# Reordered S5 steps and set-up, a split row-norm statistic, and later turns in a two-layer mixer and ConvFFN kernel

**Profile.** How to read it: one execution, slowest core, us unless ns; L and a number is a source line. 1 busy time by engine, 2 the same in 40 slices (tenths; PEclk the granted TensorE clock), 3 DMA queues, 4 the chain that set the end, 5 groups by cost and what they waited for, 6 DMA issues and landing times.

```text
span 1796.0 us, 30616 instructions; the slowest of 8 cores (1777.6 to 1796.0 us)
## 1 busy us (share of the span) xinstructions
PE 1541.2 (86%) x9325; PEld 817.9 (46%) x9325; DVE 1032.5 (57%) x2100; ACT 878.8 (49%) x2161; POOL 87.7 (5%) x186
## 2 busy tenths in 40 slices
PE   4878666699999976789999769999987866799997
PEld 2545354244444432244444336665444422566643
DVE  7466673766645314866654666774433467577644
ACT  2655134565533315865541256664342377666521
POOL 2010010000000000000000000000000000000000
PEclk9989767899999988899999889999998988899999
DMA  8330126176720374066662345667227720476381
GB/s 156 48 56 1 37 33 186 22 140 118 136 48 1 82 173 104 1 119 133 114 143 82 135 85 94 119 118 48 9 68 159 161 70 4 87 140 115 49 44 61
DMA packets 57704, 157.10 MB, mean 87 GB/s; under 512 B 23355, under 2 KB 23611, under 8 KB 47977
## 3 DMA queue, kind: packets, MB, share of 16 engines
q0 software_dynamic: 17888, 93.89, 30.6%
q1 hardware_dynamic: 39657, 61.26, 15.0%
HBM read 231.43 MB, written 18.07 MB: 139 GB/s over the span
## 4 chain that ended last, share of the span: by engine, by line
PE 67%; DMA 10%; DVE 9%; issue 7%; ACT 5%; SPq 1%; DVEq 0%; POOL 0%; ACTq 0%; POOLq 0%
PE bank L981 18%; PE bank L962 17%; PE bank L957 16%; DMA arena<-gsd 3%; PE bank L1185 2%; DMA gsd<-arena 2%; PE bank L909 2%; DVE arena L819 2%; PE bank L1625 2%; PE bank L1159 2%; DMA arena<-xp 1%; PE bank L1164 1%; PE bank L1657 1%; PE bank L1675 1%; DMA arena<-cfc 1%
## 5 line engine op out<-in xcount | busy, mean ns | idle before, releaser
L957 PE MATMUL bank<-arena 128*128 128x512 bf16 (+2 forms) x1760 | 345.8, 340 | 3.5 <-ACT arena L771 1.9
L962 PE MATMUL bank<-arena 128*128 128x512 bf16 (+2 forms) x1760 | 345.7, 340 | 1.9 <-DVE arena L1049 1.9
L981 PE MATMUL bank<-arena 128*128 128x512 bf16 (+1 forms) x1496 | 326.2, 379 | 0.0
L1057 DVE SCALAR_TENSOR_TENSOR arena<-arena 128x512 f32<-128x512 f32 (+2 forms) x220 | 141.8, 645 | 193.4 <-ACT arena L1023 192.4
L962 PEld LDWEIGHTS bank<-arena 128*128 128x128 bf16 x1760 | 172.9, 98 | 139.2 <-issue 5.8
L957 PEld LDWEIGHTS bank<-arena 128*128 128x128 bf16 x1760 | 172.2, 98 | 139.1 <-issue 6.7
L981 PEld LDWEIGHTS bank<-arena 128*128 128x128 bf16 (+1 forms) x1496 | 145.2, 97 | 173.4 <-issue 0.4
L1018 ACT COPY arena<-bank 128x512 f32<-128x512 f32 (+2 forms) x220 | 110.5, 502 | 225.5 <-PE bank L957 225.2
L795 DVE SCALAR_TENSOR_TENSOR arena<-arena,bank 128x512 f32<-128x512 f32 (+1 forms) x136 | 91.1, 686 | 194.0 <-PE bank L981 168.3
L783 ACT ACTIVATE bank<-arena 128x512 f32<-128x512 f32 (+1 forms) x136 | 81.2, 597 | 173.8 <-DVE arena L816 107.6
L1023 ACT ACTIVATE arena<-bank,arena 128x512 f32<-128x512 f32 (+2 forms) x220 | 155.0, 704 | 0.0
(11 more groups left out here) (256 smaller groups left out, 1754.3 us busy)
## 6 DMA issues: line engine op xcount, KB each, us to landing
arena<-w_gu POOLq DMA_DIRECT2D x44, 1024.0 KB, 10.2
arena<-w_dn POOLq DMA_DIRECT2D x44, 512.0 KB, 12.7
arena<-gsd SPq DMA_DIRECT2D x48, 263.0 KB, 9.5
arena<-xp SPq DMA_DIRECT2D x16, 512.0 KB, 6.9
arena<-lngb SPq DMA_DIRECT2D x8, 1024.0 KB, 10.3
arena<-w_inc POOLq DMA_DIRECT2D x8, 1024.0 KB, 11.3
yp<-arena SPq DMA_DIRECT2D x16, 512.0 KB, 2.8
gsd<-arena SPq DMA_DIRECT2D x16, 263.5 KB, 10.4
```

Source lines behind the costliest of these rows:

```text
L957: ins = pe.matmul(gb[:, :n], sv[:, k, j * 128:(j + 1) * 128], XB[:, k, c0:c0 + n], start=k == 0, stop=k == 7)
L962: ins = pe.matmul(ub[:, :n], sv[:, k, 256 + j * 128:256 + (j + 1) * 128], XB[:, k, c0:c0 + n], start=k == 0, stop=k == 7)
L981: ins = pe.matmul(bk, HID[:, k, c:c + n], WDN[:, k, h * 512:(h + 1) * 512], start=k == 0, stop=k == NH - 1)
L1057: dve.scalar_tensor_tensor(aa[:, :p], g[:, 1:1 + p], colP(fcw + NH + hj), aa[:, :p], ALU.mult, ALU.add).then_inc(*S.tap1(st, l, r))
```

**Old kernel.**

| | us |
|---|---|
| median of 3 runs | 1796.82 (1792.23 to 1798.26) |
| the profiled execution | 1797.57 |
| its span on the slowest core (core 3) | 1796.0 |
| spans of all cores | 1777.6 to 1796.0 |
| TensorE matmuls busy | 1541.2 (86%) |
| VectorE busy | 1032.5 (57%) |
| ScalarE busy | 878.8 (49%) |
| POOL busy | 87.7 (5%) |
| TensorE's share of the chain that ended last | 67% |

**Reference program.**

```python
def _even_mixer(x, ...):
    z = x @ w_in
    u_a, u_b, v_b = z[..., :D_A], z[..., D_A:D_A + D_B], z[..., D_A + D_B:]
    y_a, s_last = _s5(u_a, s0, ...)          # complex state, 32 groups x 64, gelu and GLU behind it
    v_n = _layer_norm(v_b, sgu_g, sgu_bn)
    y_b = u_b * _spatial_gate(v_n, sgu_w, sgu_b)
    return jnp.concatenate([y_a, y_b], axis=-1) @ w_out, s_last, v_n

def _odd_mixer(x, cache, ...):
    z = x @ w_in
    g = z[..., :D_C] * jax.nn.sigmoid(z[..., D_C:])
    h, new_cache = _causal_dwconv(g, cache, conv_w, conv_b)      # 31 taps
    return jax.nn.silu(_layer_norm(h, ln_g, ln_b)) @ w_out, new_cache

def _conv_ffn(x, cache, w_gate, w_up, conv_w, conv_b, w_down):
    gate, new_cache = _causal_dwconv(x @ w_gate, cache, conv_w, conv_b)   # 3 taps
    return (jax.nn.silu(gate) * (x @ w_up)) @ w_down, new_cache

for l in range(2):
    mixed = even or odd mixer of x
    x = _layer_norm(ALPHA * x + mixed, ln_mix_g[l], ln_mix_b[l])
    x = _layer_norm(ALPHA * x + _conv_ffn(x, ...), ln_ffn_g[l], ln_ffn_b[l])
```

**Change tried.** In the S5 steps the state products of the next step are issued before the output products of the last one. The swapped copy BMS of the S5 input matrix is gone: the swapped product is made as two halves of 64 output partitions, each from 64 columns of BM. In the set-up the kernel products go to four column groups of TensorE with one bank per 16 groups of states instead of 4, and POOL makes the copy CM1. The order of set-up, v products and tables is changed on TensorE, ScalarE and VectorE. In the row norm the two sums are taken in one operation between the long gain and bias operations, and the scale of the mean square is moved into the constants. In the mixers' projections a block is turned three products later instead of two. The ConvFFN cache of the second half is transposed behind items 2, 4 and 6 instead of ahead of item 0. VectorE's wait for convst moves from ahead of the first projection to the Conformer part, and the first norm has its gain and bias in a tile of its own.

```diff
     BMS_W = E_.w
-    BMS = E_.take([128, 32, 128], BF16)
+    GBT0 = E_.take([128, 2, 1024])
     CM1 = E_.take([128, 32, 128], BF16)
...
-        act.activation(bn[:n, 15:16], bn[:n, 14:15], AF.Sqrt, scale=-1.0).then_inc(*S.rsd(tag))
+        act.activation(bn[:n, 15:16], bn[:n, 14:15], AF.Sqrt, scale=-2.0 ** -20).then_inc(*S.rsd(tag))
...
+    def dve_row_sums(dve, tag, i, n):
+        bn = RBN[i % 2]
+        dve.wait_ge(*S.res[tag, 1])
+        dve.wait_ge(*S.rsq[tag, 1])
+        dve.tensor_tensor(bn[:n, 4:6], bn[:n, 0:3:2], bn[:n, 1:4:2], ALU.add).then_inc(*S.rsums(tag))
+
     def dve_row_var(dve, tag, i, n):
         bn = RBN[i % 2]
-        dve.wait_ge(*S.res[tag, 1])
-        dve.tensor_scalar(bn[:n, 12:13], bn[:n, 0:1], bn[:n, 1:2], 1.0 / 1024.0, ALU.add, ALU.mult
-                          ).then_inc(*S.rmean(tag))
-        dve.wait_ge(*S.rmean[tag])
-        dve.wait_ge(*S.rsq[tag, 1])
-        dve.tensor_scalar(bn[:n, 4:5], bn[:n, 2:3], bn[:n, 3:4], None, ALU.add).then_inc(*S.rmsq(tag))
-        dve.wait_ge(*S.rmsq[tag])
-        dve.scalar_tensor_tensor(bn[:n, 13:14], bn[:n, 12:13], bn[:n, 12:13], bn[:n, 4:5], ALU.mult, ALU.subtract
+        dve.wait_ge(*S.rsums[tag])
+        dve.scalar_tensor_tensor(bn[:n, 13:14], bn[:n, 4:5], bn[:n, 4:5], bn[:n, 5:6], ALU.mult, ALU.subtract
                                  ).then_inc(*S.rmv(tag))
+        dve.tensor_scalar(bn[:n, 12:13], bn[:n, 4:5], 1.0 / 1024.0, None, ALU.mult).then_inc(*S.rmean(tag))
         dve.wait_ge(*S.rmv[tag])
-        dve.tensor_scalar(bn[:n, 14:15], bn[:n, 13:14], 0.0, LN_EPS, ALU.min, ALU.subtract).then_inc(*S.reps(tag))
-
-    def dve_row_norm(dve, tag, i, n):
+        dve.tensor_scalar(bn[:n, 14:15], bn[:n, 13:14], 0.0, LN_EPS * 2.0 ** 20, ALU.min, ALU.subtract
+                          ).then_inc(*S.reps(tag))
+
+    def dve_row_gain(dve, tag, i, n):
         bn = RBN[i % 2]
         x = X32R[i][:n, :]
         dve.wait_ge(*S.rsd[tag])
         dve.reciprocal(bn[:n, 16:17], bn[:n, 15:16]).then_inc(*S.rrs(tag))
         if i == 0:
             dve.wait_ge(*S.gbt[tag[:3]])
-        dve.scalar_tensor_tensor(x, x, bn[:n, 12:13], GBT[:n, 0, :], ALU.subtract, ALU.mult).then_inc(*S.rgain(tag))
+        dve.wait_ge(*S.rmean[tag])
+        gbt = GBT0 if tag[:3] == (0, "mix", 0) else GBT
+        dve.scalar_tensor_tensor(x, x, bn[:n, 12:13], gbt[:n, 0, :], ALU.subtract, ALU.mult).then_inc(*S.rgain(tag))
+
+    def dve_row_bias(dve, tag, i, n):
+        bn = RBN[i % 2]
+        x = X32R[i][:n, :]
+        gbt = GBT0 if tag[:3] == (0, "mix", 0) else GBT
         dve.wait_ge(*S.rgain[tag])
         dve.wait_ge(*S.rrs[tag])
-        dve.scalar_tensor_tensor(x, x, bn[:n, 16:17], GBT[:n, 1, :], ALU.mult, ALU.add).then_inc(*S.aff(tag))
+        dve.scalar_tensor_tensor(x, x, bn[:n, 16:17], gbt[:n, 1, :], ALU.mult, ALU.add).then_inc(*S.aff(tag))
 
 
 
     def lag(which):
-        return 2
+        return 3 if which == "mix" else 2
...
         tags = row_tags(st, which, l)[-lag(which):]
-        return {2 * j + 1: t for j, t in enumerate(tags)}
+        at = (1, 2, 3) if which == "mix" and st == 0 else (1, 3, 5)
...
             if i >= 1:
                 t2, i2, _, n2 = tags[i - 1]
-                dve_row_norm(dve, t2, i2, n2)
+                dve_row_gain(dve, t2, i2, n2)
+            dve_row_sums(dve, tag, i, n)
+            if i >= 1:
+                dve_row_bias(dve, t2, i2, n2)
             dve_row_var(dve, tag, i, n)
         tag, i, c, n = tags[-1]
-        dve_row_norm(dve, tag, i, n)
+        dve_row_gain(dve, tag, i, n)
+        dve_row_bias(dve, tag, i, n)
...
-            if turned and i >= 1:
-                t2, i2, c2, n2 = tags[i - 1]
+            if turned and i >= lag(which):
+                t2, i2, c2, n2 = tags[i - lag(which)]
+                act_turn(act, t2, c2, n2)
+            if turned and i >= lag(which) - 1:
+                t2, i2, c2, n2 = tags[i - lag(which) + 1]
                 act_cast(act, t2, i2, n2)
-            if turned and i >= 2:
-                t2, i2, c2, n2 = tags[i - 2]
-                act_turn(act, t2, c2, n2)
...
+            if (st, l) == (0, 0):
+                pool.wait_ge(*S.aff[(0, "mix", 0, ROW_LAST[0])])
...
-        if st == 1:
-            for i in range(3):
-                pe_load(pe, ("cf", l), i, NS * 2, CF_COLS[i][1])
...
+            if st == 1 and r in CF_AT:
+                pe_load(pe, ("cf", l), CF_AT.index(r), NS * 2, CF_COLS[CF_AT.index(r)][1])
...
+    CF_AT = (2, 4, 6)
...
-            for i, (h0, cols) in enumerate(CF_COLS):
-                act_load(act, ("cf", l), i, NS * 2, cols, lambda k0, nk: CF[:, h0 + k0:h0 + k0 + nk, :])
...
+            if st == 1 and r in CF_AT:
+                h0, cols = CF_COLS[CF_AT.index(r)]
+                act_load(act, ("cf", l), CF_AT.index(r), NS * 2, cols, lambda k0, nk: CF[:, h0 + k0:h0 + k0 + nk, :])
...
+        dve.wait_ge(*S.convst_in[0])
...
+        for h in range(2):
+            pool.wait_ge(*S.cmf[h])
+            pool.tensor_copy(CM1.rearrange("p g (t h) -> p g t h", t=8)[:, 16 * h:16 * h + 16],
+                             CMF[:, 16 * h:16 * h + 16, 1:9, :]).then_inc(*S.cm1(h))
...
+        sp_gain(sp, (0, "mix", 0), None)
...
-                pe.wait_ge(*S.bms[7])
+                pe.wait_ge(*S.bm[7])
         xa = take_bank_at(pe, 2 * (j % 2), ("xa", st, j), "md", (st, j, 0))
         xs = take_bank_at(pe, 2 * (j % 2) + 1, ("xs", st, j), "wad", (st, j))
         for gi in range(4):
             g = 4 * j + gi
             pe.matmul(xa[:, gi * 128:(gi + 1) * 128], BM[:, g, :], U[st][:, g, :], start=True, stop=True)
-            ins = pe.matmul(xs[:, gi * 128:(gi + 1) * 128], BMS[:, g, :], U[st][:, g, :], start=True, stop=True)
+            for h in range(2):
+                ins = pe.matmul(xs[64 * h:64 * h + 64, gi * 128:(gi + 1) * 128], BM[:, g, 64 - 64 * h:128 - 64 * h],
+                                U[st][:, g, :], start=True, stop=True, tile_position=(0, 64 * h))
...
-        for q in range(8):
-            pe.wait_ge(*S.cmf[q // 4])
-            bk = take_e(pe, ("km", q), "kall", (q,))
+        for b in range(2):
+            pe.wait_ge(*S.cmf[b])
+            bk = take_e(pe, ("km", b), "kall", (b, 3))
             for gi in range(4):
-                g = 4 * q + gi
-                pe.matmul(bk[:16, gi * 128:(gi + 1) * 128], BB1[:, g, :], cmv[:, g, 0:128], start=True, stop=False)
-                ins = pe.matmul(bk[:16, gi * 128:gi * 128 + 16], ident[:16, :16], DI[:, g, :], start=False, stop=True)
-            ins.then_inc(*S.km(q))
+                for i in range(4):
+                    g = 16 * b + 4 * i + gi
+                    pe.matmul(bk[32 * i:32 * i + 16, gi * 128:(gi + 1) * 128], BB1[:, g, :], cmv[:, g, 0:128],
+                              start=gi == 0, stop=False, tile_position=(0, 32 * i))
+            for i in range(4):
+                g = 16 * b + 4 * i
+                ins = pe.matmul(r4(bk)[32 * i:32 * i + 16, :, 0:16], ident[:16, :16], DI[:, g:g + 4, :], start=False,
+                                stop=True, tile_position=(0, 32 * i))
+            ins.then_inc(*S.km(b))
...
     def pe_even(pe):
         pe.wait_ge(*S.identb[0])
-        pe_x(pe, 0, 0, 8)
-        pe_v(pe, 0, 0)
+        pe_x(pe, 0, 0, 4)
+        for i in range(4):
+            pe_v(pe, 0, 0, [i])
+            pe_x(pe, 0, 4 + i, 5 + i)
...
         for s in range(16):
+            if s < 15:
+                pe_xj(pe, (s + 1) // 8, (s + 1) % 8)
             if s == 8:
                 pe_swap(pe, 0)
             if s:
                 pe_yj(pe, (s - 1) // 8, (s - 1) % 8)
-            if s < 15:
-                pe_xj(pe, (s + 1) // 8, (s + 1) % 8)
             pe_fill(pe, s)
...
-            act.copy(sl4(BM, q), bk).then_inc(*S.bm(q, 0))
-            act.copy(sl4(BMS, q)[:, :, 0:64], bk[:, :, 64:128]).then_inc(*S.bm(q, 1))
-            act.copy(sl4(BMS, q)[:, :, 64:128], bk[:, :, 0:64]).then_inc(*S.bms(q))
+            act.copy(sl4(BM, q), bk).then_inc(*S.bm(q))
 
     def act_setup_k(act):
-        for h in range(2):
-            act.wait_ge(*S.cmf[h])
-            act.copy(CM1.rearrange("p g (t h) -> p g t h", t=8)[:, 16 * h:16 * h + 16], CMF[:, 16 * h:16 * h + 16, 1:9, :]
-                     ).then_inc(*S.cm1(h))
-        for q in range(8):
-            act.wait_ge(*S.km[q])
-            act.copy(sl4(KALL, q), r4(bank(("km", q)))[:16]).then_inc(*S.kall(q))
+        for b in range(2):
+            act.wait_ge(*S.km[b])
+            for i in range(4):
+                act.copy(sl4(KALL, 4 * b + i), r4(bank(("km", b)))[32 * i:32 * i + 16]).then_inc(*S.kall(b, i))
...
-        act_v(act, 0, 0)
+        act_v_root(act, 0, 0)
         act_ue(act, 0)
+        act_v_norm(act, 0, 0)
         act_setup_bm(act)
         act_setup_k(act)
+        act_tables(act, 0)
         act_v(act, 0, 1)
-        act_x(act, 1, 0, 4)
-        act_tables(act, 0)
-        act_x(act, 1, 4, 9)
         act_tables(act, 1)
+        act_x(act, 1, 0, 9)
...
```

(62 more changed lines are left out.)

**Predicted.** The prediction took TensorE to set the end, with 67% of the chain of waits; gains of 7, 9, 8, 14, 13 and 20 us sum to 71 us, 1796.8 - 71 = 1726 us, range 1698 to 1757.

**Effect.** Run time went down by 0.99%.

The changed kernel took 1778.76 us (median; the profiled execution 1776.25 us), the kernel before 1796.01 us on the same chip. The ratio is 0.9901, 95% interval 0.9876 to 0.9927: faster by 1.0%, 17 us, where 71 us had been forecast. Other chips ran the kernel before in up to 1807.76 us (median), so each experiment is judged by its ratio to runs of the kernel before on its own chip; some executions of this program are some per cent longer whatever the kernel, and the ratios leave them out.

What follows compares the result with a forecast made beforehand.

Steps and rivals of the forecast that it cites:

- 14 + 13 = 27 us for the two: First norm without the convst wait, 14 us; second half's ConvFFN cache transposes behind the first ConvFFN items, 13 us.
- 20 us from the row norm: Mixer rows: hiding one small operation and turning a row three products later gives back about 20 of TensorE's 51 us cast wait.
- 1.14 us behind the gain operation: One mixer row's chain, repeating every 5.2 us: 1.14 us is issue behind the gain at 345.31 us.
- The step of 24 us in the even mixer: Start, set-up and S5 steps: about 7 us, perhaps 9 us and 8 us net.
- 7 us at the start: Before the first row norm: first v products fill part of TensorE's 24.7 us wait for x, about 7 us.
- 9 in the set-up: Set-up: fp32 and small products in four overlapping column groups, ScalarE without its BMS copies; perhaps 9 us.
- 8 in the S5 steps: State products ahead of output products, against VectorE's 30.9 us wait; less the swap halves and POOL's copies, 8 us net.
- up to 12 us: S5 steps, in the case for a slower kernel: 128 half products cost as much each as whole ones, +12 us.
- The way in which the prediction saw it fail: Dear halves, S5 steps delayed some 20 us, late turns moving waits, convst and cache gains lost: about 1805 us; slower 0.02.
- one rare case: The strongest way to end on the other side, about 1805 us; chance of a slower kernel 0.02.

**Why the prediction of 71 us held for only 17.**

**The main cause of the gain: two DMA waits moved to where nothing hangs on them.** They are VectorE's wait for convst, taken from ahead of the first projection's norm, and TensorE's transposes of the ConvFFN cache, taken from ahead of the second half's first gate product. With both put back the kernel ran at 0.9987 (0.9966 to 1.0008) of the time before, against 0.9901 (0.9876 to 0.9927) with them, and the stages that they touch grew by 23.5 us (15 us by the ratios of the whole kernel, 10 to 21 by their intervals). The prediction had 14 + 13 = 27 us for the two. These steps were right in mechanism and near in size: 10.9 us came back in the first projection (it had shrunk by 14.9 in the change as a whole, and the other 4 us were not isolated), and 12.6 us in the second half (17.9 us in its two mixer projections, less 5.3 us by which the ConvFFN's gate and up products take longer with the transposes between them).

**The step that failed most: 20 us from the row norm. It cost 11 us.** The prediction took 20 of the 51 us for which TensorE waited for casts as time that hiding one small VectorE operation and a later turn would give back; the wait in that part of the kernel went up to 56.0 us. With both parts undone the kernel ran at 0.9836 (0.9778 to 0.9895) of the time before, and its four mixer projections and the four parts with the ConvFFNs' gate and up products took 855.9 us against 866.9 (means of the cores of one execution each; the intervals of the two ratios overlap).

- The statistics. The prediction counted 1.14 us behind the gain operation, at 345.31 us of the kernel before, as time in which nothing was done. VectorE was at its bias operation then, which starts at 345.25 us and takes 1.28. What the change takes out of a row is the small operations behind the bias: the first rows of the first projection come 4.5 us apart instead of 5.2. But the sum now stands between the two long operations and wants ScalarE's squares of the same row. Here is one row of the first projection in the changed kernel, on ScalarE and VectorE (start, us, operation):

```profile
320.98 1.15 ACT L766 CAST arena<-arena 128x512 bf16<-128x512 f32 x2
321.45 0.08 DVE L795 DVE_READ_ACCUMULATOR arena<-arena,bank 128x1 f32 x1
321.45 0.16 DVE L818 RECIPROCAL arena<-arena 128x1 f32<-128x1 f32 x1
321.53 1.27 DVE L823 SCALAR_TENSOR_TENSOR arena<-arena 128x1024 f32<-128x1024 f32 x1
322.02 0.61 ACT L783 ACTIVATE bank<-arena 128x512 f32<-128x512 f32 x1
322.55 0.20 ACT L783 ACTIVATION_READ_ACCUMULATOR bank<-arena 128x1 f32 x1
322.64 0.60 ACT L783 ACTIVATE bank<-arena 128x512 f32<-128x512 f32 x1
323.16 0.20 ACT L783 ACTIVATION_READ_ACCUMULATOR bank<-arena 128x1 f32 x1
323.46 0.16 DVE L802 TENSOR_TENSOR arena<-arena 128x2 f32<-128x2 f32 x1 [0.66 <-ACT bank L783]
323.64 1.28 DVE L831 SCALAR_TENSOR_TENSOR arena<-arena 128x1024 f32<-128x1024 f32 x1
```

  The squares can start only behind the cast at 320.98 and end at 323.36, so VectorE stands still for 0.66 us with the 1.28 us bias operation ready behind the sum. The later rows repeat every 5.49 us, and the chain that ended last now runs through ScalarE in each of them, where before it stayed on VectorE:

```profile
320.98 0.61 ACT arena L766
321.59 0.43 issue
322.02 1.35 ACT bank L783 x4
```

  Before, the squares ended under the bias, where they cost nothing. What the merged sum saves is lost to that wait: in the projections of layer 0 the old statistics (40.3 and 55.2 us) and the new ones (39.9 and 53.8 us, both with the turn two products later) differ by 0.4 and 1.4 us. In the Conformer projections ScalarE also has the Silu operations and loads a function table of 1.28 us between root and Silu, 12 times in the second half's (7.7 us at each of the two lines); the wait for squares there is 15.7 us in the changed kernel and 8.0 with both parts undone, and the new statistics cost 3 us and 5 us with the turn two products later (56.1 to 59.0, 67.3 to 72.3).
- The later turn. It gave no row more time, for ScalarE's cast was moved one row later with it: before and after, the cast that a turn needs stands one row ahead of it in ScalarE's queue, and now behind the 1.05 us copy of the last turn. There is one XBT tile, so a cast can't run ahead of the last turn; that this is what forbids more is read from the code and was not tried. What the later turn did add is a third row turned inside the first gate items of the first half: with two rows these took 155.6 us each, with three 157.9 and 158.0.

The error of reading was to look for the row's time on VectorE alone. TensorE's wait for casts is the far end of a chain from TensorE over VectorE and ScalarE back to TensorE, and an operation moved in it pays only where it stands on that chain; that the squares would be late was visible before: they ended at 345.98 us, 0.9 us behind the end of the gain operation at 345.07.

**The step of 24 us in the even mixer gave 6.** The forecast had 7 us at the start, 9 in the set-up and 8 in the S5 steps.

- The S5 steps: 172.6 to 171.0 us. The swapped product in two halves took back what the rest of the new order gave. With it in one piece, read unswapped and so without the copy that a correct kernel needs, the steps took 162.2 us: the halves cost 8.8 us, and the rest had given 10.4 (the new order of issue was not tried by itself). The prediction had this cost, at up to 12 us, and held it against the 30.9 us for which VectorE waited for these products; what it missed is that the longer products lengthen the very wait that the new order was to end (32.0 us after, 25.0 with one piece). TensorE is the busiest engine of the first steps, with 46.2 of the 50 us from 127 to 177 us, and a set of state products takes 1.41 us there instead of 0.61. The Trainium skill says in "TensorEngine Tiling (Array Packing)", section "Key Properties", that changing the tiling mode drains TensorE. The trace fits it, though it can't show the drain itself: starts are 0.14 to 0.18 us apart at each change and 0.06 us without one.
- The start and set-up: the first state product came 4.4 us earlier, not 16. The first v products did fill waits for x, but the u products behind them then waited 2.4 to 4.3 us for their weights and started 2.8 us earlier on the mean of the cores, not 7. The column groups did cut the set-up's kernel products, from 14.8 us to 2.5 us on the slowest cores. Most of that went into the next wait: ScalarE made the first S5 table ahead of the small root of the second v batch, VectorE waited 10.7 us for it, and TensorE 10.0 us for VectorE's gate. With the root ahead of the table the first state product came 8.5 us earlier still and the kernel ran at 0.9846 (0.9812 to 0.9880) of the time before. The kernel before had 11.7 us at the same place, where ScalarE waited for the kernel products: one cause had been replaced by another.

**The way in which the prediction saw it fail** (half products dear, POOL's copies and ScalarE's queue holding up the S5 steps, late turns that only move waits) named three of the losses. The halves' 8.8 us and the third turn's 5 us in the first half came true; ScalarE's queue did hold the set-up, by 8.5 us, though the S5 steps still began earlier than before. It did not name the squares. The kernel did not end slower, as the gain from the two waits was real. The range, 1698 to 1757 us, treated these losses as one rare case instead of taking something for each from the sum.

**What to carry to other kernels.**

A wait that one engine reports is worth its length only if nothing else ends just behind it: of the gains here, those from a DMA wait with idle engines behind it were paid (27 us forecast; 24 us by stages, 15 us by the ratios), and those from reordering a chain of three engines were not. Before a small operation is moved between two long ones, look when its inputs are ready: in an in-order queue it holds up the long one behind it. And alternating whole and split TensorE products costs at each change; here the whole swapped product, one shape throughout, gave 8.8 us, not counting the swapped copy that it needs (all wholes of a step ahead of all halves was not tried).

**What the runs showed of the hardware.**

- Two half-width products (64 output partitions each) ran side by side in 0.25 us against 0.22 us for a whole, but each change between whole and half shape took 0.14 to 0.18 us from start to start instead of 0.06: three times the time for a group of one whole and one pair (0.33 against 0.11 us).
- The 32 fp32 set-up products of one kernel matrix each (64 records) took 12.5 us, 278 ns for one, when each was followed by a small product of another shape; in four column groups, with the small ones behind them all, the same 64 records took 2.1 us at 274 ns for one, so that many of them ran side by side. The runs don't part the two causes.
- In these traces ScalarE loads a function table for 1.28 us when it goes from root to sine, from sine to root and between root and Silu; the changed order had this happen around a root of 0.21 us, and one Conformer projection has 12 such loads.
